# New tables of turns for merging four streams of steps in a streaming encoder layer

### What is the reference?

```python
def reference(...):
    xp, xs = x_prompt, x_sample                  # (1, 16384, 1024), (8, 16, 1024)
    q, k, v, u = in_proj(rms_norm(xp, g_mix_pre[l]), w_in[l])    # 1024 -> 5 x 512; u = ga * sigmoid(gb)
    a = band_attn_prompt(q, k, v, att_rel_bias[l])               # 8 heads x 64, band of 9 chunks of 64
    c = conv_branch(u_ext, w_dw[l], b_dw[l], conv_ln_g[l], conv_ln_b[l])   # width 31, group norm, silu
    xp = xp + rms_norm(merge_out(a, c, g_attn_out[l], g_conv_out[l], w_out[l]), g_mix_post[l])
    ...
    mk, mv = mem_kv(mem_prompt, g_mem_kv[l], w_mem_k[l], w_mem_v[l])
    xp = xp + rms_norm(mem_attn(rms_norm(xp, g_mem_pre[l]), mk, mv, w_mem_q[l], w_mem_o[l]), g_mem_post[l])
    ...
    xp = xp + rms_norm(sq_relu_mlp(rms_norm(xp, g_ffn_pre[l]), w_ffn_up[l], w_ffn_down[l]), g_ffn_post[l])
    # the sample rows xs take the same three steps with caches; k, v, u, mk, mv tails are outputs too
```

### Which lines change?

All four lists of `TURNS` (PE, ACT, DVE, SP) are replaced. No step is added, removed or changed, no wait or buffer is edited by hand, and the order within a stream stays. What is derived from TensorE's merged order (which weight block is loaded when, its slot, and what releases it) follows the new table. The tables are long; their heads are shown, which cover group 0, and the whole of SP's.

```diff
--- before.py
+++ after.py
 TURNS = {
-    "PE": [(0, 92), (1, 2), (0, 1), (1, 1), (0, 2), (1, 1), (0, 7), (1, 2), (0, 16), (1, 2), (0, 1), (3, 1), (0, 1),
-           (3, 1), (0, 1), (3, 1), (0, 1), (3, 2), (1, 1), (0, 1), (3, 1), (0, 1), (1, 3), (3, 1), (0, 3), (3, 1),
-           (1, 1), (0, 2), (1, 1), (3, 1), (0, 2), (1, 2), (0, 1), (1, 1), (3, 1), (0, 1), (1, 2), (0, 2), (3, 1),
-           (0, 7), (3, 1), (0, 3), (3, 1), (0, 1), (3, 1), (0, 24), (1, 11), (0, 4), (1, 1), (0, 3), (1, 1), (0, 1),
-           (3, 1), (0, 6), (3, 1), (0, 8), (1, 9), (0, 1), (1, 1), (0, 4), (1, 5), (0, 67), (3, 1), (0, 1), (3, 1),
-           (0, 4), (3, 1), (0, 4), (3, 1), (0, 2), (3, 1), (0, 3), (3, 1), (0, 4), (3, 1), (0, 4), (3, 1), (0, 7),
...
-    "ACT": [(0, 119), (3, 1), (0, 1), (3, 1), (0, 1), (3, 1), (0, 1), (3, 2), (0, 2), (3, 1), (0, 4), (3, 1), (0, 2),
-           (3, 1), (0, 2), (3, 1), (0, 2), (1, 21), (0, 1), (1, 1), (0, 2), (3, 2), (0, 7), (1, 1), (0, 1), (3, 1),
-           (1, 1), (0, 6), (3, 1), (0, 4), (1, 2), (0, 2), (1, 1), (0, 5), (1, 1), (0, 3), (3, 1), (0, 4), (1, 1),
-           (0, 7), (1, 5), (3, 1), (0, 4), (1, 1), (0, 3), (1, 1), (0, 5), (1, 1), (0, 2), (1, 3), (3, 1), (1, 3),
-           (0, 4), (1, 3), (0, 71), (3, 1), (0, 4), (3, 1), (0, 4), (3, 1), (0, 3), (3, 1), (0, 6), (3, 1), (0, 6),
...
-    "DVE": [(0, 47), (1, 1), (0, 5), (1, 1), (0, 36), (1, 1), (0, 3), (1, 1), (0, 4), (1, 1), (0, 1), (1, 1), (0, 15),
-           (1, 1), (0, 2), (1, 1), (0, 5), (1, 8), (0, 11), (1, 2), (0, 1), (1, 2), (0, 6), (1, 1), (0, 6), (1, 1),
-           (0, 1), (1, 1), (0, 4), (1, 1), (0, 9), (1, 2), (0, 5), (3, 13), (0, 2), (3, 1), (0, 1), (1, 1), (0, 6),
...
-    "SP": [(0, 80), (3, 5), (0, 12), (3, 1), (0, 25), (3, 9), (0, 116), (3, 1), (0, 56), (3, 27), (0, 140), (2, 2),
-           (0, 6), (2, 1), (0, 25), (2, 2), (0, 17), (2, 1), (0, 3), (2, 8), (0, 57), (2, 2), (0, 61), (2, 2), (0, 2),
-           (2, 1), (0, 4), (2, 2), (0, 25), (2, 3), (0, 15), (2, 1), (0, 6), (2, 2), (0, 4), (2, 2), (0, 105),
-           (2, 22)],
+    "PE": [(0, 95), (1, 1), (0, 3), (1, 1), (0, 6), (1, 2), (0, 4), (1, 3), (0, 2), (1, 2), (0, 4), (1, 3), (0, 2),
+           (1, 2), (0, 2), (1, 3), (0, 1), (3, 1), (0, 1), (1, 2), (3, 1), (0, 1), (3, 2), (0, 1), (3, 1), (0, 1),
+           (3, 1), (0, 1), (3, 1), (0, 3), (3, 1), (0, 4), (3, 1), (0, 2), (3, 1), (0, 3), (3, 1), (0, 2), (1, 11),
+           (0, 2), (3, 1), (0, 5), (1, 1), (3, 2), (0, 2), (1, 1), (0, 11), (3, 1), (0, 14), (1, 9), (0, 1), (1, 1),
+           (0, 2), (3, 1), (0, 12), (1, 5), (0, 88), (3, 1), (0, 4), (3, 2), (0, 3), (3, 1), (0, 2), (3, 2), (0, 3),
+           (3, 1), (0, 6), (3, 1), (0, 5), (3, 1), (0, 5), (3, 4), (0, 3), (3, 12), (0, 2), (3, 3), (0, 9), (3, 1),
...
+    "ACT": [(0, 119), (3, 1), (0, 1), (3, 1), (0, 1), (1, 22), (3, 2), (0, 1), (1, 1), (3, 1), (0, 1), (1, 1), (0, 1),
+           (3, 1), (1, 2), (0, 3), (1, 1), (0, 2), (3, 2), (0, 2), (3, 1), (0, 2), (1, 1), (0, 2), (1, 1), (0, 3),
+           (3, 2), (0, 3), (3, 1), (0, 6), (1, 3), (0, 1), (1, 1), (0, 4), (1, 1), (0, 2), (3, 1), (0, 1), (1, 2),
+           (0, 6), (1, 1), (0, 4), (1, 1), (0, 2), (1, 1), (0, 2), (1, 4), (0, 4), (3, 1), (0, 2), (1, 1), (0, 5),
+           (1, 1), (0, 2), (3, 1), (0, 1), (1, 1), (0, 7), (3, 1), (0, 83), (3, 1), (0, 3), (3, 1), (0, 3), (3, 1),
...
+    "DVE": [(0, 35), (1, 1), (0, 5), (1, 1), (0, 55), (1, 1), (0, 1), (1, 1), (0, 2), (1, 3), (0, 11), (1, 2), (0, 2),
+           (1, 3), (0, 4), (1, 2), (0, 2), (1, 3), (0, 1), (1, 8), (0, 12), (1, 3), (0, 6), (1, 2), (0, 6), (1, 1),
+           (0, 8), (1, 3), (0, 6), (1, 1), (0, 1), (1, 1), (0, 7), (1, 1), (3, 13), (1, 2), (0, 6), (1, 2), (0, 1),
...
+    "SP": [(0, 196), (3, 14), (0, 38), (3, 2), (0, 138), (3, 27), (0, 67), (2, 3), (0, 41), (2, 11), (0, 57), (2, 2),
+           (0, 67), (2, 3), (0, 5), (2, 3), (0, 19), (2, 3), (0, 1), (2, 2), (0, 85), (2, 2), (0, 45), (2, 22)],
 }
```

### What does the profiler show before the change?

The page is one execution under the profiler, slowest core; times in us unless marked ns, Lnnn a source line. Parts: engine busy times, 40 slices in busy tenths (PEclk is TensorE's granted clock), DMA queues, the critical chain, the costliest instruction groups (busy, mean ns, idle before and its releaser), DMA issues.

```text
span 1234.1 us, 20723 instructions; the slowest of 8 cores (1219.2 to 1234.1 us)
## 1 busy us (share of the span) xinstructions
PE 1061.4 (86%) x6748; PEld 536.4 (43%) x6748; DVE 590.6 (48%) x922; ACT 680.6 (55%) x1519; POOL 101.1 (8%) x152
## 2 busy tenths in 40 slices
PE   3857956676998688999999789998998899999997
PEld 1334633233445444444446444443455444444443
DVE  2352467634454665252428766055547652262114
ACT  3442557435656756635338776455459862457334
POOL 1011000010010000001010001101000000000000
PEclk9967976788998899999999899999999999999999
DMA  9959774177689845566798988999965235348451
GB/s 177 204 69 151 130 163 90 57 149 176 152 147 211 195 119 74 155 98 95 221 207 229 234 202 190 214 261 215 324 249 186 72 115 180 130 140 287 153 171 69
DMA packets 94359, 205.44 MB, mean 166 GB/s; under 512 B 10450, under 2 KB 68736, under 8 KB 83088
## 3 DMA queue, kind: packets, MB, share of 16 engines
q0 software_dynamic: 72032, 148.04, 55.0%
q1 hardware_dynamic: 22224, 56.09, 15.2%
HBM read 211.20 MB, written 49.54 MB: 211 GB/s over the span
## 4 chain that ended last, share of the span: by engine, by line
PE 59%; DMA 13%; ACT 10%; issue 8%; DVE 7%; SPq 2%; ACTq 0%; DVEq 0%; POOL 0%; another core or an unknown queue 0%; POOLq 0%
PE p_PB L867 15%; PE p_PB L1117 12%; PE p_PA L873 11%; PE p_PA L867 9%; DMA s_ring<-wup 4%; DMA s_ring<-w_in 3%; PE p_PA L1117 2%; SPq L1858 2%; PE p_PA L1024 2%; PE p_PA L987 2%; ACT s_P L1272 2%; DMA s_U<-s_mixT 2%; PE p_PT L930 2%; DMA copies<-s_ring 2%; PE p_PB L873 1%
## 5 line engine op out<-in xcount | busy, mean ns | idle before, releaser
L867 PE MATMUL p_PB<-s_hnB,s_ring 128*128 128x512 bf16 (+1 forms) x1088 | 246.1, 379 | 5.1 <-DMA s_ring<-wup 3.1
L1117 PE MATMUL p_PB<-s_ring,s_hid 128*128 128x512 bf16 x896 | 207.4, 385 | 4.7 <-ACT s_hid L1407 3.4
L867 PEld LDWEIGHTS p_PB<-s_hnB,s_ring 128*128 128x128 bf16 x1088 | 106.2, 99 | 123.4 <-issue 13.2
L867 PE MATMUL p_PA<-s_UV,s_ring 128*128 128x512 bf16 x640 | 144.7, 386 | 2.3 <-DVE s_UV L1492 1.9
L1405 ACT ACTIVATE s_tCB<-p_PB 128x512 f32<-128x512 f32 (+1 forms) x160 | 82.2, 514 | 110.1 <-PE p_PB L867 105.8
L1765 DVE TENSOR_TENSOR s_acc<-s_acc,p_PB 128x512 f32<-128x512 f32 x84 | 56.5, 683 | 170.0 <-PE p_PB L1117 169.5
L1117 PEld LDWEIGHTS p_PB<-s_ring,s_hid 128*128 128x128 bf16 x896 | 87.4, 99 | 108.9 <-issue 12.7
L873 PE MATMUL p_PA<-s_ring,s_mixT 128*128 128x512 bf16 x512 | 118.4, 388 | 3.5 <-DVE s_xt L1746 2.1
L867 PEld LDWEIGHTS p_PA<-s_UV,s_ring 128*128 128x128 bf16 x640 | 63.1, 99 | 79.3 <-issue 8.0
L987 PE MATMUL p_PA<-s_UV,s_KR 128*128 128x256 bf16 x320 | 62.5, 295 | 37.3 <-ACT s_P L1269 18.2
L1407 ACT ACTIVATE s_hid<-s_tCB 128x512 bf16<-128x512 f32 x128 | 80.6, 630 | 12.1 <-ACT s_tCB L1405 0.4
(11 more groups left out here) (245 smaller groups left out, 1423.0 us busy)
## 6 DMA issues: line engine op xcount, KB each, us to landing
s_ring<-copies POOLq DMA_DIRECT2D x60, 1024.0 KB, 7.1
copies<-s_ring POOLq DMA_DIRECT2D x27, 1024.0 KB, 15.2
s_ring<-wup POOLq DMA_DIRECT2D x16, 1024.0 KB, 14.4
s_ring<-wdn POOLq DMA_DIRECT2D x16, 1024.0 KB, 16.4
s_ring<-w_in POOLq DMA_DIRECT2D x10, 1024.0 KB, 16.5
s_xt<-xh SPq DMA_DIRECT2D x16, 512.0 KB, 8.9
y<-s_acc SPq DMA_DIRECT2D x14, 512.0 KB, 6.4
s_gbc<-gpost SPq DMA_DIRECT2D x12, 512.0 KB, 10.1
```

The lines of the kernel that those rows point to most:

```text
L867: m = mm(out[:, 0:n], lhsT=w[:, kc, oc * 128:(oc + 1) * 128], rhs=src[:, kc, c0:c0 + n], start=(kc == 0), stop=(kc == 7))
L1117: m = mm(out[0:r, :], lhsT=hidden(g)[:, (8 * c + kc) % 12, ti * 128:ti * 128 + r], rhs=w[:, kc, :], start=(kc == 0 and (c == 0 or not whol ...
```

### What were the times without the change?

| | before |
|---|---|
| time of the kernel, two runs | 1231.06 and 1303.68 us (median 1267.37) |
| profiled execution, own time | 1235.52 us |
| its span, slowest core (core 4) | 1234.1 us |
| spans of the 8 cores | 1219.2 to 1234.1 us |
| granted TensorE clock, mean of a core | 0.931 to 0.941 |
| PE busy | 1061.4 us (86%), 6748 matmuls |
| ACT busy | 680.6 us (55%) |
| DVE busy | 590.6 us (48%) |
| POOL busy | 101.1 us (8%) |

### Faster or slower?

Slower: a run takes 0.73% more time than it did.

| | before | after |
|---|---|---|
| time, median of the runs compared | 1233.0 us | 1241.9 us |
| ratio to the kernel before | | 1.0073 (1.005 to 1.0096) |
| mean span of a core (the mean core) | 1228.6 us | 1230.5 us |
| span of the slowest core, mean over them | 1233.5 us | 1241.2 us |
| profiled execution, slowest core (core 4) | 1234.1 us | 1240.5 us |

The change made the kernel slower by 0.7%, about 9 us. The medians are of the runs in which all cores had their usual clock, which the run of 1303.68 us had not. The kernel before was timed again beside the experiments, in two sessions: 1233.4 us beside the first four, 1235.8 us beside the last two.

The account below looks back on a forecast made before the run. TensorE was taken to bound the kernel, with its gaps in group 0. From 1234 us, 10 us in group 0 and 2 us in the later groups were taken off, giving 1222 us, range 1204 to 1246 us.

Parts of the forecast that it names:

- group 0's gaps would shrink by about 10 us: Group 0: earlier convolution steps shorten TensorE's waits of 31.8 us together; about a third, 10 us, was taken as gain.
- nothing would be lost behind group 0: Groups after group 0: they wait less, so a gain of 2 us was counted there and no loss.
- the term of 2 us: Later groups: 2 us of gain for both placement and the weight ring.
- a stall on a load: A change of weight slots could add this to the slower case of about 1252 us; no size or place given.
- a slower case of 1252 us: Group 0: scores wait twice as long on the exponentials, 18 us more, with no gain elsewhere; time about 1252 us.
- the clock might come sooner as gaps close: Group 0: full clock granted sooner, one way to a gain over 2%, called possible, not likely; that gain's chance 0.18.
- nothing was to be had late in the run: 1080 to 1140 us: TensorE busy all 60 us at full clock, same 66 last fill steps, so no gain.

### Why was the prediction wrong?

**Main cause.** In three spots the new tables change what stands ahead of what around a transfer, on engines that issue in program order, and TensorE waits there. Two of the spots lie in the last attention stretch (group 3, the last 512 tokens), which costs more than the new order gains ahead of it. With the new tables up to group 3's input projection and the old ones behind it the kernel took 1228.5 us, 0.9959 of the kernel before; with the new tables throughout it took 1241.9 us, 1.0073. So on the mean core (the mean of the eight cores' spans) the head of the new order was worth 9.5 us and its tail cost 11.4; on the slowest core, which sets the time, the tail cost 14.2.

**That group 0's gaps would shrink by about 10 us: held in sum.** The prediction took a third of 31.8 us of waits (scores on exponentials, the two kinds of transposes). On the profiled core these waits fell to 23.8 us, and the mean core of six reached the output projection of group 0's memory attention 8.1 us earlier (308.9 for 317.0 us). PE's busy time from 60 to 240 us rose from 118.7 to 125.6 us. That the sum came out is in part luck, as the waits did not shrink alike: the convolution tail's transposes gave 5.7 us (6.6 to 0.9), the scores only 2.5 (17.9 to 15.4), and the attention's transposes nothing (7.3 to 7.5).

**That nothing would be lost behind group 0: this step failed.** The sum gave the later groups 2 us of gain, for placement and weight loads together, because they waited less before. But short waits there meant that the old order had those steps in places that fitted; it said nothing of the places in the new one. Three of these were bad:

- TensorE's first convolution step of group 3 stood ahead of the last q and of k. It needs U, the convolution's input, which 16 transfers bring; issuing them took SyncE 10.2 us, and TensorE came to the step 7.7 us behind the first issue (profiled core). All six cores read waited, 6.4 us on the mean. With the first three convolution steps back in their old places, and the two slabs that VectorE makes next with them, the mean core was 6.2 us faster and the time 1237.3 us.
- VectorE's norms of group 2's end, which wait for a load, stood ahead of the last two accumulations, which empty the PSUM banks that TensorE needs. The gap was 3.0 us on the mean of six cores. With this undone too the time was 1231.8 us, 0.997 of before.
- SyncE's transfers of U for group 1 stood behind the bulk (spills, caches, x and the gains). With no wait for U ahead of them, SyncE issued the caches, x and the gains between 340 and 352 us, beside the weight load that TensorE waited for next: 14.6 us on the mean of six cores, at the first MLP step. With U ahead again, in SyncE's table alone, the bulk came behind it, from 367 us on; the gap was 2.2 us, the mean core 7.2 us faster, the time 1234.1 us.

So the term of 2 us missed a larger gain as well as the losses. With the third spot undone, the stretch from group 0's memory attention to group 2's projection took 276.1 us, 14.1 less than before (six cores, one execution each). Against it, the stretch from group 3's projection to its third MLP block took 8.8 us more than before in the kernel as changed.

The prediction did name a stall on a load, by a change of weight slots, as something that could be added to a slower case of 1252 us, with no size and no place. None of the three spots is one of slots: the weight block that TensorE waited for at the first MLP step was issued 7.4 us earlier than before (336.15 for 343.55 us) and landed late. The diff showed the place of this one: the fill's run in SyncE's table that holds group 1's U stood behind 289 steps of the main stream before and behind 372 after.

**That the clock might come sooner as gaps close: it went both ways.** From 60 to 120 us the granted clock rose from 0.65 to 0.74 of 2.4 GHz; in the next two windows of 60 us it was 0.86 for 0.89 and 0.68 as before. But behind the new wait it fell: in 355 to 370 us, where TensorE was busy 0.56 of 15 us, and in 385 to 400 us it was 0.62 and 0.66, where the kernel before had 1.00 and 0.98. Core 4 of the kernel after, windows around the wait:

```profile
355.00:370.00 15.00, 0.56 (x10) 0.41 (x9) 2.93 (x4) 0.00 (x0) 0.00 (x0) 0.62 0.89 230
370.00:385.00 15.00, 12.08 (x76) 5.86 (x76) 1.14 (x3) 8.66 (x18) 0.87 (x1) 0.81 1.05 249
385.00:400.00 15.00, 12.65 (x89) 7.32 (x90) 2.18 (x4) 5.60 (x14) 1.75 (x2) 0.66 1.05 168
```

**That nothing was to be had late in the run, as TensorE had no gaps there: held for the last 97 us only.** From the third block of the last MLP on both kernels take 96.8 us. But there was something to lose: the bad place of the norms lies just ahead, inside the window from 1080 to 1140 us that had no gap before.

**What stays open.** The mean core lost 1.9 us, the slowest 7.7. The distance between them grew from 4.9 to 10.7 us. It was 7.9 to 11.4 us in every kernel with the new order ahead of group 3, with the tail undone or the 14.6 us wait undone too, and 6.8 us in two runs of the old order with the new tail. Why the cores drift apart more was not found. Two waits for weights differ much from core to core in the kernel after and may have a part in it, which is not shown: the one on the first MLP block is 13.6 to 19.9 us, and one at group 3's projection is 6.8 and 5.8 us on cores 6 and 0, 2.0 on core 7 and at most 1.1 on the others. The kernel before has no wait for a copied weight block above 1.3 us anywhere. No edit was aimed at this fourth wait, and it still reached 6.7 us with the two spots in group 3 undone.

I also held the wait on the first MLP block for the work of the other weight loads issued with it; with none issued behind it until it had landed the wait was still there (16.9 us on the profiled core), which refutes it. The two edits in group 3 give back what the whole old tail gives, as far as the runs can tell: 0.997 (0.9952 to 0.9988) and 0.9959 (0.9941 to 0.9977) of the kernel before, each timed beside it. All three spots undone together were not run, so it is not shown what the rest of the new order is worth.

### What carries over to other kernels?

A merged order for engines that run in order is only as good as its few steps that wait for a transfer. When such an order is worked out anew, list those steps on every engine, the queue of transfers too, and compare what stands between the issue and the first use with the time that the issue and the landing take in the trace. Waits that were short under the old order are no bound for what the new one can lose. And a gain in one stretch and a loss in another can be told apart in one pair of runs, by cutting the tables at a step ahead of which both orders have done the same steps.

### What did the runs show of the hardware?

A weight load almost came to a standstill while bulk transfers of SyncE were under way. From 348 to 360 us queue 1, SyncE's, moved 1.93 MB in 103 packets and queue 0, that of the weight loads, 0.25 MB in 221, where queue 0 by itself had moved 2.48 MB in the same 12 us before. The block of 1 MB then took 34 us from issue to use (336.15 to 369.99 us). It was no better when this block was the only weight load in that window: queue 1 moved 1.87 MB, queue 0 0.23 MB. With SyncE's bulk put behind the window queue 0 moved 2.55 MB. So SyncE's traffic took the rate, and not the other weight loads.

The Trainium skill, "DMA: Bandwidth & Descriptors", section "Queues, rings and completion order", says that each DMA engine takes turns between the queues that have work, a packet at a time. If the packets of the view are those of the page, a queue of large packets would get most of the bytes, and the traces agree in direction: a packet of queue 1 held 18.7 KB here (1.93 MB by 103), one of queue 0 1.1 KB. The turns themselves no run here shows. The same page, section "Issuing engines are not separate DMA queues", says that transfers of all issuing engines run on the same 16 DMA engines. That one queue's traffic can slow the other's fits it.
